# Attention blocks reordered round the residuals, one division for both head groups, and the up projection started before the last norms

### What does this kernel compute?

```
h = rms_norm(x, norm_mix_g);  proj = h @ w_in          # q, k, v, u
attn = window_attention(rope(q), rope(k), v, sink)     # 128-token blocks, band of three blocks
ys = s5_bidirectional(u, ...);  ys = gelu(ys);  ys = ys * sigmoid(ys @ w_glu)
mixed = concat(rms_norm(attn, norm_attn_g), rms_norm(ys, norm_ssm_g))
x = x + mixed @ w_out
h = rms_norm(x, norm_ffn_g)
up = depthwise_conv(h @ w_up, conv_w, conv_b)          # width 3
x = x + (silu(up[:, :D_FF]) * up[:, D_FF:]) @ w_down
return rms_norm(x, norm_final_g)
```

### What was edited?

Input projection: the squares of group 1 stand wholly before the loop, group 1's tiles are normalised before group 0's rotation, two of its tiles are transposed between the q columns, and from group 1 on the squares of group g+2 stand between the u copies. Attention: the two head groups' denominators, reciprocals and scalings become one instruction each over both banks; VectorE takes the masks and the halves of the residual in turn, h2b goes one block later, and mixed (n) comes last in the round; ScalarE's round is copy of mixed, two exponentials, norm scale, third exponential, attention scale, copy of h2T (n-4). TensorE transposes h2b of n-3 at the end of its round. The first two tiles of the up projection stand before the transposes of the last two blocks.

```diff
@@ -431,8 +431,11 @@
                         ins = pe.matmul(pf[:, 0:nn], w_in_bf[:, k, c * 128:(c + 1) * 128], hT[:, k, 0:nn],
                                         start=(k == 0), stop=(k == 7))
                     ins.then_inc(pe_done, pe_up("q", g, c))
-                    if g == 0 and c == 1:
-                        rotated(0, 4)
+                    if g == 0:
+                        if c == 1:
+                            rotated(0, 4)
+                        else:
+                            turned_tile(1, c)
                     if g and c == 1:
                         turned_tile(g + 1, 1)
                 for j in range(qkv_tiles(g)):
@@ -442,8 +445,8 @@
                                         start=(k == 0), stop=(k == 7))
                     ins.then_inc(pe_done, pe_up("v", g, j))
             if g == 0:
-                for j in (2, 3, 0, 1):
-                    turned_tile(1, j)
+                turned_tile(1, 0)
+                turned_tile(1, 1)
 
 
         def s_bank(*emptied_by):
@@ -627,7 +630,7 @@
             pe.wait_ge(act_done, act_at("p", n, n))
             pe.wait_ge(dve_done, dve_at("p", n, n + 1))
             for g in range(2):
-                pog = place["o", n, g] = q_bank("dve", "attn", n, g)
+                pog = q_bank("dve", "attn", n)
                 for j in range(4):
                     for kb in blocks:
                         ins = pe.matmul(pog[:, j * 65:(j + 1) * 65], PT[n % 2][kb - n + 1][:, g, j * 128:(j + 1) * 128],
@@ -691,39 +694,47 @@
             if t:
                 squares_summed(t - 1)
         squares_summed(4)
-        for n in range(19):
+        psq.left(psq.emptied)
+        for n in range(18):
             if n < 17:
                 values(n)
-            if 1 <= n <= 17:
+            if n >= 1:
                 mixed_turned(n - 1)
             if n + 1 < 17:
                 scores(n + 1, n)
                 scores(n + 1, n + 1)
-            if 1 <= n <= 17:
+            if n >= 1:
                 mixed_out(n - 1, 0)
             if n + 1 < 17:
                 scores(n + 1, n + 2)
-            if 1 <= n <= 17:
+            if n >= 1:
                 mixed_out(n - 1, 1)
-            if n >= 2:
-                normed_out(n - 2)
+            if n >= 3:
+                normed_out(n - 3)
         psf.left([ps_s.emptied[0]] * 2 + [ps_s.emptied[1]] * 2 + psq.emptied)
 
-
-        pe.wait_ge(act_done, act_at("h2T", 16))
+        def upward(p, t):
+            t0 = t * TW
+            n = min(TW, T_OWN - t0)
+            if p == 0:
+                pe.wait_ge(act_done, act_at("h2T", (t0 + n) // 128))
+            for gv in range(2):
+                if t == 0 and p % 2 == 0:
+                    pe.wait_ge(wub_in[(p // 2) % 2 * 2 + gv], 16 * (p // 4 + 1))
+                pf = place["up", p, t, gv] = f_bank("dve", "tap2", p, t, gv)
+                for k in range(8):
+                    ins = pe.matmul(pf[:, 0:n + 2], wub[(p // 2) % 2 * 2 + gv][:, k, p % 2 * 128:p % 2 * 128 + 128],
+                                    h2T[:, k, 1 + t0:3 + t0 + n], start=(k == 0), stop=(k == 7))
+                ins.then_inc(pe_done, pe_up("up", p, t, gv))
+
         pe.wait_ge(pool_done, pool_at("h2T0"))
+        upward(0, 0)
+        normed_out(15)
+        upward(0, 1)
+        normed_out(16)
         for p in range(NPAIR):
-            for t in range(NT):
...
+            for t in range(0 if p else 2, NT):
+                upward(p, t)
 
         pe.wait_ge(wdn_in, 16 * NPAIR)
         for n in range(16):
@@ -983,12 +994,9 @@
 
         for g in range(8):
             n_parts = (0, 2, 3, 3, 2, 2, 2, 2)[g]
-            if g == 0:
-                rotated(0, 0)
-                rotated(0, 4)
             if g < 7:
                 norm_group(g + 1)
-            if 0 < g < NQKV_G:
+            if g < NQKV_G:
                 rotated(g, 0)
                 rotated(g, 4)
             if g == 0:
@@ -1079,29 +1087,27 @@
                 from_states(c + 1)
 
 
-        def masked(n):
-            for kb in (n - 1, n + 1):
-                if kb >= 0:
-                    m = msk[:, 0:128] if kb == n - 1 else msk[:, 128:256]
-                    pt = PT[n % 2][kb - n + 1][:].rearrange("p g (j t) -> p (g j) t", j=4)
-                    v.wait_ge(act_done, act_at("p", n, kb))
-                    tt(pt, pt, m.unsqueeze(1).to_broadcast([128, 8, 128]), MUL, "p", n, kb)
+        def masked(n, kb):
+            if kb >= 0:
+                m = msk[:, 0:128] if kb == n - 1 else msk[:, 128:256]
+                pt = PT[n % 2][kb - n + 1][:].rearrange("p g (j t) -> p (g j) t", j=4)
+                v.wait_ge(act_done, act_at("p", n, kb))
+                tt(pt, pt, m.unsqueeze(1).to_broadcast([128, 8, 128]), MUL, "p", n, kb)
 
         def attended(n):
             h = n % 2
-            for g in range(2):
-                o3 = place["o", n, g][:, 0:260].rearrange("p (j d) -> p j d", j=4)
-                rd = rden[h][:, 4 * g:4 * g + 4]
-                v.wait_ge(pe_done, pe_at("o", n, g))
-                tt(rd, o3[:, :, 64], esink[:, 4 * g:4 * g + 4], ADD, "den", n, g)
-                after("den", n, g)
-                v.reciprocal(out=rd, in_=rd).then_inc(dve_done, dve_up("rden", n, g))
-                after("rden", n, g)
-                tt(attn[h][:, 256 * g:256 * g + 256].rearrange("p (j d) -> p j d", j=4), o3[:, :, 0:64],
-                   rd.unsqueeze(2).to_broadcast([128, 4, 64]), MUL, "attn", n, g)
+            o4 = wide[:, 4:6, 0:260].rearrange("p g (j d) -> p g j d", j=4)
+            rd = rden[h][:].rearrange("p (g j) -> p g j", g=2)
+            v.wait_ge(pe_done, pe_at("o", n, 1))
+            tt(rd, o4[:, :, :, 64], esink[:].rearrange("p (g j) -> p g j", g=2), ADD, "den", n)
+            after("den", n)
+            v.reciprocal(out=rden[h][:], in_=rden[h][:]).then_inc(dve_done, dve_up("rden", n))
+            after("rden", n)
+            tt(attn[h][:].rearrange("p (g j d) -> p g j d", g=2, j=4), o4[:, :, :, 0:64],
+               rd.unsqueeze(3).to_broadcast([128, 2, 4, 64]), MUL, "attn", n)
             if n >= 2:
                 v.wait_ge(pe_done, pe_at("mT", n - 2))
-            after("attn", n, 1)
+            after("attn", n)
             v.scalar_tensor_tensor(out=mixed[h][:], in0=attn[h][:], scalar=1.0, in1=attn[h][:], op0=MUL, op1=MUL,
                                    accum_out=bst[:, B_SQA, n:n + 1]).then_inc(dve_done, dve_up("sqa", n))
 
@@ -1129,16 +1135,15 @@
                                        in1=ident_f[:], op0=MUL, op1=MUL, accum_out=bst[:, B_SQS, n:n + 1]).then_inc(
                     dve_done, dve_up(*(("ssq", t) if b == nb - 1 else ("ssq_b", n))))
 
-        def residual(n):
+        def residual(n, hf):
             i = n % 3
             v.wait_ge(xc_in[i], 16 * (n // 3 + 1))
             if n >= 3:
                 v.wait_ge(x1_out[i], 16 * (n // 3))
                 after("h2b", n - 3)
-            for hf in range(2):
-                v.wait_ge(pe_done, pe_at("x1", n, hf))
-                cols = slice(hf * 512, (hf + 1) * 512)
-                stt(x1[i][:, cols], place["x1", n, hf][:], bst[:, B_RS, n:n + 1], xc[i][:, cols], MUL, ADD, "x1", n, hf)
+            v.wait_ge(pe_done, pe_at("x1", n, hf))
+            cols = slice(hf * 512, (hf + 1) * 512)
+            stt(x1[i][:, cols], place["x1", n, hf][:], bst[:, B_RS, n:n + 1], xc[i][:, cols], MUL, ADD, "x1", n, hf)
 
         def normed_residual(n):
             v.wait_ge(act_done, act_at("rsf", n))
@@ -1150,7 +1155,7 @@
         v.tensor_copy(out=msk[:], in_=msk_f[:]).then_inc(dve_done, dve_up("msk"))
         after("msk")
         v.wait_ge(gains_in, 32)
-        masked(0)
+        masked(0, 1)
         v.wait_ge(ys_in, 16 * 32)
         for t in range(5):
             gated(t)
@@ -1161,17 +1166,21 @@
                 for k in range(4):
                     ts(wout_bf[:, 4 + k, :], wst_ssm[:, k, :], gcol[:, k:k + 1], None, MUL, ALU.bypass, "wout", k)
         squares_summed(4)
-        for n in range(19):
+        for n in range(20):
             if n < 17:
                 attended(n)
-            if n >= 2:
-                normed_residual(n - 2)
+            if n + 1 < 17:
+                masked(n + 1, n)
+            if n >= 3:
+                normed_residual(n - 3)
+            if 1 <= n <= 17:
+                residual(n - 1, 0)
+            if n + 1 < 17:
+                masked(n + 1, n + 2)
+            if 1 <= n <= 17:
+                residual(n - 1, 1)
             if n < 17:
                 attn_mixed(n)
-            if n + 1 < 17:
-                masked(n + 1)
-            if 1 <= n <= 17:
-                residual(n - 1)
 
 
         for p in range(NPAIR):
@@ -1292,8 +1301,7 @@
                 act(vst[g % 2][:, j, :].rearrange("p (g d) -> p g d", g=2)[:, :, 0:64],
                     place["v", g, j][:, 0:128].rearrange("p (g d) -> p g d", g=2), AF.Copy, "v", g, j)
 
-        square(1, 0)
-        square(1, 1)
+        squares(1)
```

(41 more changed lines are left out.)

### Where does the old version spend its time?

One profiled execution on the slowest core, in us unless ns is written; L12 is line 12 of the kernel. 1 busy time (PEld: TensorE's weight loads), 2 busy tenths in 40 slices (PEclk: granted clock), 3 DMA queues, 4 the chain that ended last, 5 costly groups with the idle time before them and its releaser, 6 DMA issues.

```text
span 1013.3 us, 18336 instructions; the slowest of 8 cores (1001.4 to 1013.3 us)
## 1 busy us (share of the span) xinstructions
PE 816.4 (81%) x5850; PEld 446.2 (44%) x5894; DVE 741.8 (73%) x1285; ACT 543.1 (54%) x963; POOL 193.0 (19%) x224
## 2 busy tenths in 40 slices
PE   1879976464562376877777999999999999999996
PEld 1335543343451243333334555555555554444442
DVE  5687878999998096777774999998999996233333
ACT  5556574676480245776764666666666664211111
POOL 1112100000000120000001444444444443000000
PEclk9999998786885697899897999999999999999998
DMA  8885583224659709433320044443444222133333
GB/s 258 290 251 145 155 239 65 38 48 95 132 108 179 191 23 187 126 125 126 116 94 28 15 63 63 63 63 54 63 63 57 40 41 63 65 102 125 106 103 125
DMA packets 77261, 108.76 MB, mean 107 GB/s; under 512 B 14464, under 2 KB 54448, under 8 KB 77168
## 3 DMA queue, kind: packets, MB, share of 16 engines
q1 hardware_dynamic: 44944, 73.05, 26.1%
q0 software_dynamic: 31936, 34.49, 18.3%
q10 hardware_dynamic: 288, 0.06, 0.0%
HBM read 96.85 MB, written 29.66 MB: 125 GB/s over the span
## 4 chain that ended last, share of the span: by engine, by line
PE 54%; DVE 23%; issue 10%; ACT 8%; DMA 3%; SPq 1%; DVEq 1%; POOL 0%; ACTq 0%; POOLq 0%
PE wide L724 21%; PE wide L734 15%; DVE cv L759 9%; DVE mm L753 5%; PE wide L417 4%; PE wide L676 4%; DVE x1t L759 2%; PE wide L431 2%; DMA wst<-w_in 2%; DVE mm L1040 2%; ACT PT L1226 2%; ACT h2b L1226 2%; PE wide L411 1%; PE psb L361 1%; PE wide L646 1%
## 5 line engine op out<-in xcount | busy, mean ns | idle before, releaser
L724 PE MATMUL wide<-h2T,wub 128*128 128x412 bf16 (+1 forms) x1760 | 311.0, 339 | 1.6 <-ACT h2T L1226 1.6
L759 DVE SCALAR_TENSOR_TENSOR cv<-wide,cw,cv 128x410 f32<-128x410 f32 (+1 forms) x440 | 280.0, 644 | 36.0 <-ACT cv L1226 9.3
L724 PEld LDWEIGHTS wide<-h2T,wub 128*128 128x128 bf16 x1760 | 171.6, 98 | 140.9 <-issue 5.1
L1226 ACT ACTIVATE cv<-wide,cb,cw 128x410 f32<-128x410 f32 (+1 forms) x220 | 152.4, 693 | 111.8 <-PE wide L724 111.7
L734 PE MATMUL wide<-wdn,actT 128*128 128x512 bf16 x689 | 151.2, 379 | 2.0 <-DVE cv L759 1.2
L1636 POOL TENSOR_TENSOR actT<-cv,cv 128x410 bf16<-128x410 f32 (+1 forms) x110 | 116.3, 1058 | 175.2 <-ACT cv L1226 132.6
L734 PEld LDWEIGHTS wide<-wdn,actT 128*128 128x128 bf16 x704 | 68.8, 98 | 84.2 <-issue 1.4
L753 DVE TENSOR_TENSOR x<-wide,x1r 128x512 f32<-128x512 f32 x32 | 22.0, 691 | 96.3 <-DMA x1r<-x_scr 64.4
L1226 ACT ACTIVATE stat<-stat,epsc 128x1 f32<-128x1 f32 x16 | 4.7, 295 | 108.6 <-DVE stat L753 108.6
L1226 ACT ACTIVATE cv<-cv 128x410 f32<-128x410 f32 (+1 forms) x110 | 58.6, 534 | 0.0
L417 PE MATMUL wide<-hT,w_in_bf 128*128 128x512 bf16 x216 | 52.4, 386 | 3.3 <-DVE hT L925 2.2
(11 more groups left out here) (185 smaller groups left out, 1188.3 us busy)
## 6 DMA issues: line engine op xcount, KB each, us to landing
xt<-x SPq DMA_DIRECT2D x32, 512.0 KB, 10.1
wub<-w_up POOLq DMA_DIRECT2D x22, 512.0 KB, 8.8
xc<-x SPq DMA_DIRECT2D x17, 512.0 KB, 4.1
x_scr<-x1t POOLq DMA_DIRECT2D x17, 512.0 KB, 4.8
x1r<-x_scr SPq DMA_DIRECT2D x16, 512.0 KB, 3.7
y<-yo SPq DMA_DIRECT2D x32, 256.0 KB, 2.1
wdn<-w_down POOLq DMA_DIRECT2D x22, 256.0 KB, 3.8
wst<-w_in SPq DMA_DIRECT2D x8, 640.0 KB, 20.6
```

The costliest lines, as they stand in the source:

```text
L724: ins = pe.matmul(pf[:, 0:n + 2], wub[(p // 2) % 2 * 2 + gv][:, k, p % 2 * 128:p % 2 * 128 + 128], h2T[:, k, 1 + t0:3 + t0 + n], start=(k ...
L759: v.scalar_tensor_tensor(out=out, in0=a, scalar=s, in1=b, op0=op0, op1=op1).then_inc(dve_done, dve_up(*key))
L1226: a.activation(out=out, in_=in_, func=func, **how).then_inc(act_done, act_up(*key))
```

### What were the times without the change?

| what | value |
|---|---|
| time, median of 3 | 1013.71 us (1010.73 to 1013.75) |
| profiled execution: time, span | 1014.87 us, 1013.3 us |
| busy: PE, DVE, ACT, POOL | 816.4, 741.8, 543.1, 193.0 us |
| up projection's matmuls on PE (line 724), 110 tile pairs | 311.0 us |
| one block, 474.92 to 483.77 us | 8.85 us; busy PE 6.44, DVE 6.70, ACT 6.32; granted clock 1.00 |
| the block before it, 466.07 to 474.92 us | 8.85 us; busy PE 7.49; granted clock 0.81 |
| ACT in a block: mixT and two exponentials; norm scale; third exponential; attention scale | 2.43; 1.77; 1.01; 0.59 us |
| PE in a block: values, both head groups; transposes of mixed | 0.83; 0.39 us |
| end of the attention part, 526 to 541 us | 15.00 us; busy PE 7.44, DVE 4.82, ACT 6.68; granted clock 0.74 |

### Did it help?

The kernel now needs 1.5% less time.

The changed kernel takes 997.84 us (median of 4) against 1012.22 us for the kernel before; the ratio is 0.9849, 95% interval 0.9827 to 0.987. That is 14 to 15 us less. In some executions the cores of one die run at a lower clock and the kernel takes longer; the ratios leave those out. It is faster, as forecast, but by more than the forecast 7 us, and just under the range, which began at 998.

A forecast was written before the change was run, and what follows sets the result against it. Order, not busy time, sets the attention blocks' pace, with ScalarE's round becoming serial with TensorE. Rounds +2, first three rounds -2, end -7, input projection -2 sum to -9 us, of which 7 kept: 1007 us, range 998 to 1015.

The forecast's parts named there:

- The end of the attention part: Last residual to up projection: three up groups fill TensorE's gap from 534.07 to 540.99; net gain 5 us, plus 2 us.
- its smaller term: End of the attention part: 2 us more gained since mixT no longer waits for the last norm scale.
- The first three rounds: Start of the attention blocks: no wait for the norm's transposes of an older block, so 2 us less.
- The input projection: First group, TensorE waiting for late transposed tiles: squares and norms first give back about 2 us, delaying first stores as much.
- The attention rounds behind them: 13 later blocks: ScalarE's 6.8 us in series with TensorE's 2.0, 8.8 us at full clock; +0.15 us each, +2 us.
- half clock in some rounds: Later attention rounds: up to 9.7 us where TensorE has half its clock, against 8.8 at full clock.
- ScalarE's part: Attention round: mixT and two exponentials 2.43, norm scale 1.77, third exponential 1.01, attention scale 0.59, h2T 1.01; together 6.8 us.
- The strongest counter-case: Attention: longer wait halves TensorE's clock, rounds 9.5 us, 13 cost 9 us, up groups return 3: 1017 us; slower 0.16.

### Why the forecast had the direction right and the size too small

The measured gain of 14 to 15 us has three parts, each priced by runs. The up projection begun ahead of the last norms is worth about 7 us: alone on the kernel before it took 1006.58 us instead of 1013.36, and taking it away from the changed kernel cost 7.4 us. The attention rounds are worth 5.7 us, give or take 3, as what is left when the two other parts are set off; in the traces of the slowest cores 14 rounds take 5.5 us less. The input projection's order is worth 2.6 us (1010.93 us alone).

So the main cause of the measured gain is that TensorE fills its wait for the last norms with the next stage's work, about 7 us. The main cause of the gap to the forecast is the attention round, which was to get longer and got shorter. ScalarE's pass of 6.6 us used to be followed by a VectorE turn of 2.26 us, 8.85 us together. It is now followed by a TensorE turn of 1.96 us at full clock, 8.54 us together. The forecast also summed its parts to 9 us less and kept only 7 of them.

**The end of the attention part: right, but for its smaller term.** The forecast said that three groups of the up projection fit into the wait for the last norms, 5 us net. From the last residual to the first product of the gate it is 12.5 us instead of 17.05, and the products run 2.0 us shorter; that is 6.55 us. It counted 2 us more because the copy of `mixed` no longer waits for the last norm scale. Between the residuals of the last two blocks six cores gain only 0.6 us (6.27 to 5.69); the two cores whose clock was down in the last block before gain 2.3 us (7.95 to 5.69).

**The first three rounds: right.** They were to be 2 us shorter, as they have no wait for the transposes of an older block. They take 23.8 us instead of 25.75.

**The input projection: right in size, not in place.** The forecast was 2 us won in the first group, from earlier squares and norms, with the first stores held up by as much. The copies of u start 2.5 us later and take 4.0 us less; alone this gives 2.6 us. But the second group's copies still start 2.1 us later than before and the fifth group's 4.4 us later. The gain comes between the fifth group and the last copy. There the edit has spread the squares between the copies of u, which the forecast did not count (no run takes that edit alone), so the right number is luck.

**The attention rounds behind them: the path was right, the size wrong, and this is the step that failed.** The forecast said that ScalarE's whole round would come in series with TensorE's transposes, values and mixed transposes, because the transposes' bank is only freed by ScalarE's last copy and the values stand behind them. The trace shows exactly that: 6.58 us of ScalarE and 1.96 us of waiting. Moving the transposes behind the values brought full-clock rounds to 8.2 us, and moving the norm scale into ScalarE's wait brought rounds of 7.98 us and 989.23 us in all. But the forecast put the round at 8.8 us and, with half clock in some rounds, at 0.15 us above before, 2 us lost over 13 rounds. The 12 rounds behind the first three take 103.1 us instead of 106.2, 8.59 a round instead of 8.85: 3.1 us gained. Two terms were mis-sized, by about as much each:

- ScalarE's part was summed from the ends of instructions, 6.8 us. Back to back, an exponential lasts 1.02 us but the next instruction starts 0.92 us after its start, and the whole is 6.58 us (6.59 in the kernel before). With TensorE's 1.96 us the round is 8.54 us where the forecast had 8.8, 0.26 us less.
- Half clock in some rounds was to add 0.2 us to the mean round. It did not come: over the rounds the clock fell once on one of eight cores, where before it fell five or six times on each. A few longer rounds of 8.83 and 8.70 us are all that stands against these two.

That the clock stays full has its own condition, which the forecast did not have: it gave the division of both head groups in one instruction no part in the rounds. With the division apart, in six instructions, the kernel takes 1003.26 us, the clock is 0.87 to 0.90 and the same 12 rounds take 107.7 us. Its ratio of 0.9906 (0.9874 to 0.9939) is the product of the two other parts alone (0.9974 and 0.9935, together 0.9909), so the new rounds then give nothing that the noise would show. With the same six divisions and only the bank released late, the clock is 1.00, the 12 rounds take 103.1 us and the kernel 996.45 us. So what keeps the clock is that TensorE's first half of the output projection waits for the second head group too. VectorE's shorter work is worth nothing here.

The cost of the clock is plain, as TensorE's turn is on the path: transposes, values and mixed transposes hold ScalarE up 1.96 us at the full 2.4 GHz and 3.04 us where the clock has fallen to 1.2 GHz. The Trainium skill, "TensorE: Matmul & The Clock Gate", section "Part 1: The HAM clock gate", says that the array's clock is set by how busy the engine has been recently, and its table has an idle state at 1.2 GHz and a busy one at 2.4 GHz. The trace agrees on these two levels: the eight 512-column matmuls of an output follow each other every 0.216 us at full clock, and where it is down every 0.43 us.

The strongest counter-case, rounds of 9.5 us with TensorE at half clock, was a real mechanism: it is what the kernel with the division apart shows in its slow rounds (up to 9.75 us). The changed kernel avoids it with a wait of 0.98 us ahead of the output projection that looks like a loss.

### What carries over to other kernels?

When two engines take turns on the path, write the round as a sum of one engine's pass and the other's turn, take each from start to start, and see whose turn it is (here a turn of 2.26 us gave way to one of 1.96 us) and what could run in it; the norm scale moved there gave 8.6 us more. TensorE, where it is ahead of its need, may be better held back: here an earlier release of its bank joined two waits into a longer one and cost it its clock. Work that needs nothing from the last blocks (here six banks of the next stage) belongs into their latency, and its gain adds up with the rest nearly undiminished.

### What was not expected of the hardware?

Releasing a bank later made the kernel 6.8 us faster (1003.26 to 996.45 us), with the same work on every engine: TensorE's granted clock rose from 0.87 to 0.90 up to 1.00. The length of the longest wait does not settle it by itself. Rounds with waits of 0.98 and 1.64 us, or 1.33 and 1.71 us, kept the full clock on the cores shown, and a wait of 2.63 us was followed by half clock. But in the kernel with the transposes behind the values one wait of 1.55 us was followed by half clock and the four of 1.53 to 1.55 us in the rounds ahead of it were not. In the kernel before, on one core, a wait of 1.66 us at 452.6 us kept the full clock and one of the same length at 461.5 us did not. Which pattern of work and waiting lets the clock fall stays open; that the release decides it in this kernel is shown.
